# Attention signalled head by head: each head's scores, peak and exponential with a signal of its own, and the shares between the two peaks

## The reference: a step of a hybrid encoder, of which the change touches the attention

Each of two layers projects the tokens (1024 prompt tokens and 8 samples of 16 tokens), and runs three mixers over them: a gated delta rule (GDN), an attention over selected keys, and a state-space mixer (SSD). An output projection and a feed-forward block follow. The attention of a query block is

## Time and profile before

| | |
|---|---|
| median of 3 runs | 4181.23 us (4179.35 to 4192.59) |
| the profiled execution | 4182.27 us, span 4179.8 us |
| PE / PEld busy | 3958.8 us (95%) / 2221.1 us (53%) |
| DVE / ACT busy | 2237.8 us (54%) / 1082.9 us (26%) |
| attention, layer 0, 800 to 850 us | PE 44.63, DVE 25.65, ACT 22.97 of 50 us |
| attention, layer 0, 850 to 900 us | PE 46.09, DVE 23.12, ACT 20.38 of 50 us |
| chain that ended last | PE 80%, DVE 11%, DVE's sequencer 3%, ACT 2% |

### The profile page before, as it was taken

How to read it: one execution, slowest core, us unless ns; L and a number is a source line. 1 busy time by engine, 2 the same in 40 slices (tenths; PEclk the granted TensorE clock), 3 DMA queues, 4 the chain that set the end, 5 groups by cost and what they waited for, 6 DMA issues and landing times.

```text
span 4179.8 us, 54686 instructions
## 1 busy us (share of the span) xinstructions
PE 3958.8 (95%) x21234; PEld 2221.1 (53%) x21264; DVE 2237.8 (54%) x4580; ACT 1082.9 (26%) x2250; POOL 66.7 (2%) x124
## 2 busy tenths in 40 slices
PE   6999998889999999999999999979899999999997
PEld 3545554567555555545555455546675555555553
DVE  3256667546355444554542576674463554445446
ACT  2246553334210000000022465524341100000001
POOL 0000000000000000000000000000000000000000
PEclk9999999999999999999999999989999999999998
DMA  6234111323322231120132121122323111101111
GB/s 226 75 129 141 46 57 44 114 90 126 106 76 91 95 118 61 41 86 31 42 119 82 50 78 50 59 80 106 112 74 121 36 41 41 41 31 67 60 36 61
DMA packets 128066, 327.94 MB, mean 78 GB/s; under 512 B 10816, under 2 KB 61696, under 8 KB 121280
## 3 DMA queue, kind: packets, MB, share of 16 engines
q1 hardware_dynamic: 107968, 268.79, 18.5%
q0 software_dynamic: 9792, 35.86, 2.2%
q10 hardware_dynamic: 10048, 19.80, 1.6%
HBM read 261.42 MB, written 54.47 MB: 76 GB/s over the span
## 4 chain that ended last, share of the span: by engine, by line
PE 80%; DVE 11%; DVEq 3%; ACT 2%; issue 2%; ACTq 1%; DMA 0%; SPq 0%
PE PS L1407 36%; PE PS L867 11%; PE PS L1151 5%; PE PS L1430 4%; DVE big L2048 3%; PE PS L852 2%; DVE big L2051 2%; DVE big L2227 2%; PE PS L976 2%; PE PS L1318 2%; PE PS L1500 1%; DVE hT L2051 1%; PE PS L801 1%; PE PS L1338 1%; PE PS L905 1%
## 5 line engine op out<-in xcount | busy, mean ns | idle before, releaser
L867 PE MATMUL PS<-hT,ring 128*128 128x512 f32 (+1 forms) x2304 | 831.9, 505 | 2.7 <-ACTq L1726 2.7
L867 PEld LDWEIGHTS PS<-hT,ring 128*128 128x128 f32 x2304 | 366.5, 193 | 319.2 <-issue 302.8
L1407 PE MATMUL PS<-hT,ring 128*128 128x512 f32 x832 | 367.5, 593 | 5.6 <-issue 5.6
L1407 PE MATMUL PS<-xT 128*128 128x512 f32 x704 | 309.9, 592 | 3.4 <-DVEq L2804 2.7
L1407 PE MATMUL PS<-hT,xT 128*128 128x512 f32 x704 | 310.8, 594 | 0.0
L1407 PEld LDWEIGHTS PS<-hT,ring 128*128 128x128 f32 x832 | 157.1, 190 | 205.1 <-issue 204.9
L1760 ACT ACTIVATE big<-xT,tk 128x896 bf16<-128x896 f32 (+2 forms) x192 | 231.7, 1207 | 55.4 <-DVEq L2244 43.7
L2227 DVE TENSOR_SCALAR_CACHE_REDUCE big<-xT,tk 128x384 bf16<-128x384 f32 (+5 forms) x262 | 215.1, 821 | 25.8 <-issue 0.5
L1151 PE MATMUL PS<-big,ring 128*128 128x512 f32 x512 | 227.0, 592 | 0.0
L1407 PEld LDWEIGHTS PS<-xT 128*128 128x128 f32 x704 | 133.5, 190 | 172.8 <-issue 167.7
L1571 ACT ACTIVATE big<-big 128x1152 f32<-128x1152 f32 x72 | 83.8, 1163 | 543.5 <-DVEq L2987 529.6
(11 more groups left out here) (393 smaller groups left out, 5307.5 us busy)
## 6 DMA issues: line engine op xcount, KB each, us to landing
big<-in_w_ada SPq DMA_DIRECT2D x80, 512.0 KB, 6.1
ring<-in_w_in SPq DMA_DIRECT2D x54, 512.0 KB, 3.6
scr<-big POOLq DMA_DIRECT2D x40, 576.0 KB, 3.1
ring<-in_w_gate SPq DMA_DIRECT2D x44, 512.0 KB, 3.6
ring<-in_w_up SPq DMA_DIRECT2D x44, 512.0 KB, 4.5
ring<-in_w_out SPq DMA_DIRECT2D x32, 512.0 KB, 3.5
hT<-in_kcache SPq DMA_DIRECT2D x16, 1024.0 KB, 6.5
hT<-in_vcache SPq DMA_DIRECT2D x16, 1024.0 KB, 7.0
```

Of the source, the lines that this page charges most:

```text
L867: x = mm(PS[:, o:o + m], w[:, k, :], hT[:, k, c0:c0 + m], start=(k == 0), stop=(k == KT - 1))
L1407: i = mm(bank(b), w[:, k, :], x[:, k, :], start=(k == 0), stop=(k == n - 1))
```

```diff
--- before.py
+++ after.py
@@ -156,9 +156,9 @@
     def __init__(self, sem, per_layer, unit, first):
         self.sem, self.per_layer, self.unit, self.first, self.made = sem, per_layer, unit, first, 0
 
-    def up(self):
-        self.made += 1
-        return self.sem, self.unit
+    def up(self, times=1):
+        self.made += times
+        return self.sem, times * self.unit
 
     def at(self, l, n):
 
@@ -330,8 +330,8 @@
         bis_cnt = signal("bis_cnt", 32 if ACT_FROM < 7 else 0)
         mask_ready = signal("mask_ready", 1)
         kc_in, vc_in = signal("kc_in", 8, 16), signal("vc_in", 8, 16)
-        att_logits, att_max, att_exp, att_diag, att_pt, att_ptc = [
-            signal("att_" + n, NU if n == "diag" else NS) for n in ("logits", "max", "exp", "diag", "pt", "ptc")]
+        att_logits, att_max, att_exp = [signal("att_" + n, 2 * NS) for n in ("logits", "max", "exp")]
+        att_diag, att_pt, att_ptc = [signal("att_" + n, NU if n == "diag" else NS) for n in ("diag", "pt", "ptc")]
         att_o = signal("att_o", 12)
         att_oc = signal("att_oc", 12)
         att_om, att_os = signal("att_om", 4), signal("att_os", 4)
@@ -736,7 +736,7 @@
                     for i in range(T_HOPS):
                         u = T_STEPS[i - 1] if 1 <= i <= NS else (0, 0, 0)
                         if u[0] == "s" and u[2] == 0:
-                            sp.wait_ge(*att_logits.at(l, i))
+                            sp.wait_ge(*att_logits.at(l, 2 * i))
                             if u[1] < 3:
                                 load_k(u[1] + 1)
                             else:
@@ -749,7 +749,7 @@
                             sp.wait_ge(*att_o.at(l, T_OUT[n]))
                             load_v(T_STEPS[n][1] + 1)
                         if i == T_HOPS - 1:
-                            sp.wait_ge(*att_logits.at(l, NS))
+                            sp.wait_ge(*att_logits.at(l, 2 * NS))
                         yield
 
                 lanes = dict(D=proj_sp(), I=index_sp(), G=gdn_sp(), S=ssd_sp(), T=att_sp())
@@ -1270,11 +1270,10 @@
 
                     def logits(i):
                         t, hp, c = T_STEPS[i]
-                        if i:
-                            pe.wait_ge(*att_exp.at(l, i))
                         if t == PT0 and hp == 0:
                             pe.wait_ge(*mask_ready.at(l, 1))
                         if t == "s":
+                            pe.wait_ge(*att_exp.at(l, 2 * i))
                             p, both = hp, selb[:, 2 * hp:2 * hp + 2, :]
                             if c == 0:
                                 pe.wait_ge(*kc_in.at(l, 2 * p + 2))
@@ -1285,21 +1284,21 @@
                                     for r in range(2):
                                         key = kc[r][:, x, c0:c0 + m] if c0 < PAST else rot[:, K_ + x, TPR:TOK]
                                         n = mm(PS[HALF[r], z:z + m], qz[:, 2 * p + r, x, :], key, start=False, stop=(x == 1))
-                            n.then_inc(*att_logits.up())
+                            n.then_inc(*att_logits.up(2))
                             return
                         m, c0 = width(i), 512 * c
                         dst = [PS[:, L_AT + 512 * h:L_AT + 512 * h + m] for h in range(2)]
-                        if t >= PT0:
-                            m0 = 2 * SC_OFF[t - PT0] + c0
-                            for h in range(2):
+                        for h in range(2):
+                            if i:
+                                pe.wait_ge(*att_exp.at(l, 2 * i - 1 + h))
+                            if t >= PT0:
+                                m0 = 2 * SC_OFF[t - PT0] + c0
                                 mm(dst[h], ident_b, masks[:, m0:m0 + m], start=True, stop=False)
-                        for h in range(2):
                             n = mm(dst[h], rot[HALF[h], Q_ + hp, t * 128:(t + 1) * 128], rot[HALF[h], K_ + hp, c0:c0 + m],
                                    start=(t < PT0), stop=(t >= PT0))
-                        if t < PT0:
-                            for h in range(2):
+                            if t < PT0:
                                 n = mm(dst[h][:, m - 128:m], ident_b, neg_b, start=False, stop=True)
-                        n.then_inc(*att_logits.up())
+                            n.then_inc(*att_logits.up())
 
                     def turn(i):
                         (t, hp, c), u = T_STEPS[i], T_UNIT[i]
@@ -1901,22 +1900,26 @@
                     def weigh(i):
                         (t, hp, c), u = T_STEPS[i], T_UNIT[i]
                         st, pr = stat[u % 2], prob[u % 2]
-                        sc.wait_ge(*att_max.at(l, i + 1))
                         if c == 0 and u >= 2:
                             sc.wait_ge(*att_pt.at(l, T_END[u - 2] + 1))
                         if t == "s":
                             x, m = (0, 1024) if c == 0 else (1024, 128)
+                            sc.wait_ge(*att_max.at(l, 2 * i + 2))
                             act_(pr[:, x:x + m], PS[:, L_AT:L_AT + m], ACT.Exp, scale=0.125, bias=st[2 + c][:, 0:1],
                                  accum_out=st[4 + c][:, 0:1])
-                        else:
-                            m = min(512, (t + 1) * 128 - 512 * c)
-                            for h in range(2):
-                                x = h * 1024 + c * 512
-                                act_(pr[:, x:x + m], PS[:, L_AT + 512 * h:L_AT + 512 * h + m], ACT.Exp, scale=0.125,
-                                     bias=st[2 + c][:, h:h + 1], accum_out=st[4 + c][:, h:h + 1])
-                        if c == 1:
-                            act_(st[7], st[6], ACT.Exp)
-                        dr().then_inc(*att_exp.up())
+                            if c == 1:
+                                act_(st[7], st[6], ACT.Exp)
+                            dr().then_inc(*att_exp.up(2))
+                            return
+                        m = min(512, (t + 1) * 128 - 512 * c)
+                        for h in range(2):
+                            x = h * 1024 + c * 512
+                            sc.wait_ge(*att_max.at(l, 2 * i + h + 1))
+                            act_(pr[:, x:x + m], PS[:, L_AT + 512 * h:L_AT + 512 * h + m], ACT.Exp, scale=0.125,
+                                 bias=st[2 + c][:, h:h + 1], accum_out=st[4 + c][:, h:h + 1])
+                            if c == 1:
+                                act_(st[7][:, h:h + 1], st[2][:, h:h + 1], ACT.Exp, scale=-1.0, bias=st[3][:, h:h + 1])
+                            dr().then_inc(*att_exp.up())
 
                     def keep(i):
                         t, hp, c = T_STEPS[i]
@@ -2563,7 +2566,7 @@
                     dr().then_inc(*wout_added.up())
 
                 def ssd_dve():
-                    dv.wait_ge(*att_logits.at(l, NS))
+                    dv.wait_ge(*att_logits.at(l, 2 * NS))
                     V.memset(hst, 0.0)
                     for c in range(4):
                         V.tensor_scalar(y1[0][:, c * 128:(c + 1) * 128], ident, par[:, P_SD + c:P_SD + c + 1], None, ALU.mult)
@@ -2650,20 +2653,12 @@
                         V.tensor_copy(qz[o, :, h // 2, h * TS:(h + 1) * TS], smp(rot[o, Q_ + h // 2, :]))
                     dr()
 
-                    def peak(i):
+                    def peak_samples(i):
                         t, hp, c = T_STEPS[i]
                         st = stat[T_UNIT[i] % 2]
-                        dv.wait_ge(*att_logits.at(l, i + 1))
-                        if t == "s":
-                            w, m = 1, 1024 if c == 0 else 128
-                            V.reduce_max(st[c][:, 0:1], PS[:, L_AT:L_AT + m], AX.X)
-                            if c == 0:
-                                V.memset(st[0][:, 1:2], 0.0)
-                            else:
-                                V.memset(st[1][:, 1:2], 0.0)
-                        else:
-                            m = min(512, (t + 1) * 128 - 512 * c)
-                            V.reduce_max(st[c], PS[:, L_AT:L_AT + 1024].rearrange("p (h k) -> p h k", h=2)[:, :, 0:m], AX.X)
+                        dv.wait_ge(*att_logits.at(l, 2 * i + 2))
+                        V.reduce_max(st[c][:, 0:1], PS[:, L_AT:L_AT + (1024 if c == 0 else 128)], AX.X)
+                        V.memset(st[c][:, 1:2], 0.0)
                         dr()
                         if c == 1:
                             tt_(st[1], st[0], st[1], ALU.max)
@@ -2673,13 +2668,26 @@
                         if c == 1:
                             tt_(st[6], st[3], st[2], ALU.subtract)
                             dr()
+                        dr().then_inc(*att_max.up(2))
+
+                    def peak(i, h):
+                        t, hp, c = T_STEPS[i]
+                        st = [x[:, h:h + 1] for x in stat[T_UNIT[i] % 2]]
+                        m = min(512, (t + 1) * 128 - 512 * c)
+                        dv.wait_ge(*att_logits.at(l, 2 * i + h + 1))
```

(17 more changed lines are left out.)

## The result

The changed kernel takes 4267.94 us (median of 4 runs, 4264.44 to 4281.02) against 4183.48 us before (median of 4): a ratio of 1.0205, 95% interval 1.0176 to 1.0233, or 84 us more. Slower was forecast, but the time lies above the range.

What follows compares the result with a forecast made beforehand. The prediction took TensorE's program order to set the pace where the change acts. Split scores 18 us plus moved share 22 less 8 given back made 32 us more; it predicted 4213 us, range 4186 to 4240.

Steps and rivals of the forecast that it cites:

- 18 us for the split: Score products in logits: a mask product between the heads ends their overlap, 13 us, plus some 5 us for narrower ones.
- 22 for the moved `share`: Diagonals for turn come later behind the first head's peak: 45 us gross, half counted as hidden, 22 us.
- 8 given back: Attention: earlier exponentials, a shorter second-chunk peak and VectorE's waits for ScalarE before share save an estimated 8 us.
- TensorE's program order sets the pace: Where the change acts, TensorE is busy 44 to 46 of 50 us; starting logits earlier by head frees little.
- The third part of the 8 us: VectorE's waits for ScalarE before share, such as one of 1.49 us, shrink; no separate size given.
- the half that was to be hidden: Half of the 45 us delay of diagonals disappears under delta rule waits that are there anyway, leaving 22 us.
- The other side, 4169 us: Heads' scores still overlap, VectorE's peak shortens the round, diagonal waits halve, about 12 us; faster by over 0.3%: chance 0.10.

## Why the prediction had the direction right and the size wrong

The main cause of the 84 us is the new place of `share`, the VectorE step that makes the diagonals for TensorE's transposing products: it now stands behind the peak of the next step's first head. With `share` put back ahead of both peaks, and all else as changed, the kernel took 4215.0 us instead of 4267.9: 53 us come back. The other 31 us are the price of splitting the two heads' score products (4215.0 against 4184.1 us with that undone too). Signals, peaks and exponentials by head, left alone, took 4184.1 us against 4184.6 before, a ratio of 0.9999 (0.9987 to 1.0011). How the 84 us divide depends on the order in which the two are undone: moved alone, with the scores side by side as before, `share` costs 88 us (4272.5 against 4184.1), no less than the whole change.

The forecast was 18 us for the split, 22 for the moved `share` and 8 given back, 32 in all; measured were 31, 53 and nothing.

Point by point, where "the stage" is, in each layer, the stretch from the attention's first score product to the first product behind the attention (409.2 us before and 494.7 after, both layers together):

- *TensorE's program order sets the pace, and earlier exponentials free little.* Right, and more so than forecast: 8 us were to be given back, but with the signals, peaks and exponentials by head alone the kernel kept its time. The third part of the 8 us, VectorE's waits for ScalarE before `share`, comes only with `share` moved and was not measured by itself.
- *Splitting the scores costs 18 us.* Too small, and closer to the measured cost than its parts deserve, since by luck two errors cancel in it. Each TensorE instruction of the split pairs was priced at 0.44 us, the rate of full-height products that follow each other closely; it took 0.60 us (57.7 us for 96) against 0.30 side by side. The split alone, made in the kernel before, added 36.6 us of busy time to the stage. But 15.1 us of waits for the diagonals vanished under it, and the kernel took 19 us more; in the changed kernel with `share` first the split costs 31 us. The Trainium skill, "TensorEngine Tiling (Array Packing)", Key Properties, states that different tiles of the array "can execute LdWeights and Matmul in parallel"; the trace agrees, with 0.30 us for each instruction of a pair and 0.60 alone. A full-height product placed between the two ended that.
- *Moving share delays the diagonals by 1.1 to 2 us in 30 hops, 45 us gross, of which half is hidden: 22 us.* This step failed, at the half that was to be hidden. The mechanism was right: with `share` between the peaks, the chain ran from head 0's scores over its peak and `share` to the transposing products, and TensorE's waits for the diagonals were 41.5 us against 9.4 with `share` first, 32.1 us more. None of that was hidden: TensorE's idle time in the stage grew by 32.0 us (67.4 against 35.4), and its idle time other than these waits stayed at 26 us. The forecast had half of the delay disappear under waits of the delta rule, and the runs show no such saving.
- *What had no term in the sum: TensorE's clock.* With `share` between the peaks, time at 1.2 GHz in the stage went from 72 to 143 us, and the same instructions, in the same order, were busy 30.9 us longer. So in the two profiled executions idle time of 32 us cost some 63 us in the stage; by the medians it cost 53 us. That the clock was a cause of its own was tested by adding work: four useless products ahead of each delayed wait, 36.3 us in all, brought the time at 1.2 GHz down to 65 us and the kernel from 4267.9 to 4243.7 us, and the rest of the stage's instructions were busy 31.6 us less. With the scores side by side and eight such products it went from 4272.5 to 4233.5 us. The Trainium skill, "TensorE: Matmul & The Clock Gate", Part 1, puts it so: "the default state is throttled, and activity releases the throttle". The trace agrees: with 15.8 us of waits for the diagonals the granted clock of the stage was 0.94, with 41.5 us it was 0.86 to 0.87.
- *The other side, 4169 us, if the scores still overlap and VectorE's peak fills its wait.* The scores did not overlap. With them side by side again and `share` still between the peaks, the waits for the diagonals rose to 78.9 us and the kernel took 4272.5 us, so the overlap would not have saved it.

The two costs don't add: split scores cost 31 us with `share` first, and nothing that can be measured with `share` between the peaks (4267.9 against 4272.5 us). There TensorE runs head 1's mask and scores while it would otherwise wait for the diagonals: in a hop that was compared, it waited for 1.67 us with the scores split and 3.04 us with them side by side, though the transposing products started 3.0 us after head 0's peak began in both. What stays open is how the 53 us divide exactly: 24 us is what the added products won back, and they themselves took time in the turns where the wait was shorter than they were.

## What to carry to other kernels

Before an operation is moved on a helper engine, ask which product of the pacing engine waits for its output, and whether the new place puts another wait ahead of it: `share` had all it needed, and was made to wait for scores that it doesn't use. A wait added to TensorE can cost more than itself, once as idle time and once as slower products after it. Here, in a stage whose granted clock was already below full, 32 us of added waits cost 53 us with the scores split, and 54 us cost 88 with them side by side: about 1.6 times in both. Two half-height products that ran at once here did so only while they stood next to each other in program order; with a full-height product between them each cost double.

## What was not expected of the hardware

Useless work made the kernel faster: 120 identity products (240 TensorE instructions), 36.3 us of TensorE time, took 24 us off, as the granted clock in the stage rose from 0.86 to 0.94. In the variant with the scores side by side 240 products (64.7 us) took 33 to 39 us off, and the clock rose from 0.87 and 0.89 to 0.94 and 0.96. And an instruction of a half-height product of 512 columns standing alone took 0.60 us of TensorE's time (57.7 us for 96), more than the 0.44 us of a full-height one in a long row of its kind (310.8 us for 704). The profile's timeline has the two instructions of such a product end after 1.12 us, and the next product start 1.05 us after they began.
